# Indexer keys rotated without the root, their bias added apart, loads in buffers of their own and gate work between the relus

## Chip, cores and metric
One Trainium2 chip, 8 cores, each with its own 128 query tokens. Every core runs the same program on its own inputs, without exchange between cores. The metric is the device time of the slowest core in microseconds.

## The reference
A block of a streaming encoder over x (1024 tokens x 1024, float32). After an RMS norm one projection `P = h @ W_in` feeds two mixers:

```
g_log = log_sigmoid(g_lr @ gate_w2 + gate_b) / 16          # gates of gated linear attention
i_k   = rope(layernorm(i_k, idx_k_norm_w, idx_k_norm_b))   # indexer keys, 64 wide
i_q   = rope(i_q)                                          # 4 indexer heads
score = sum_h i_w[h] * relu(i_q[h] . i_k)                  # per query and key
sel   = the 256 best allowed keys of each query            # then softmax attention over them
gla_mixer(g_q, g_k, g_v, g_log, g_r), rmsnorm, silu(r)
x = x + rmsnorm([gla, dsa] @ W_out);  x = x + rmsnorm(W2 relu(W1 rmsnorm(x))^2)
```

The layer norm of the indexer keys takes a mean and a variance over the 64 values of a key. RMS norm's factor `rstd` per token multiplies every projection after the matmul, since the matmul runs on x times the norm's weights.

## The kernel before, in words
Tokens are rolled so that a core's own block is the last (7) of 8 blocks of 128. Weights and activations are split into a high part (float32r, written by ACT's copy: `high`, line 817) and a low part (DVE's or POOL's subtraction: `low`, lines 1255 and 1110), and PE does three matmuls for a product (`three`, lines 368 to 370). Each engine has its own list of instructions in a written order; they meet only by semaphores. SP issues all loads in one queue (lines 309 to 356), each into a raw slot; `load` first waits until the slot's user before it was split.

The start, which the change touches: XT0 to XT3 are x transposed, a quarter each. ACT scales them (`xt_hi`) and squares them, DVE makes `xt_lo` and adds the squares, PE does `small_projection` (U0: gate inputs, indexer keys and indexer weights, line 421) and `late_keys` (the keys and values KD of blocks 7 to 4). PE turns the small projection into rows (line 449) and sums the squares over partitions (line 483). DVE makes `mean_sq` (line 1299), POOL raises it to the power -0.5 (`rstd`, line 1131).

Indexer keys, on DVE: times `rstd` (line 1305), mean, difference, variance, times the norm's weight, four `gates` in between (line 1330), times the root of the variance from POOL (line 1137), plus the bias, rotation into `ik_d` (line 1350), four more `gates`. POOL rotates the indexer queries (lines 1116 to 1123). PE turns both (lines 504 and 508), ACT and DVE split them, and DVE does the low part of KG (the gated attention's keys) before the low part of the indexer keys (line 1370). `indexer_logits` (line 520) follows.

Then comes a loop over 8 half rows: ACT's relu into one of two buffers (line 906), DVE's weighted sum into `scores` (lines 1379 and 1384). A relu waits for the sum two before it. ACT does abs, exp and ln of the gates (lines 863, 866 and 869) partly ahead of the loop, DVE ends them in `log_gates` (line 1360), POOL adds them up in `later` (lines 1148 to 1154), and PE makes cumulative sums from them (line 537). After the last sum DVE begins the threshold search over `scores` (32 steps, line 1396), POOL begins with the low parts of XN0 and DQ0 (line 1110) and then weighs the keys of each block (line 1162), and PE does `gla_keys` and `token_sums` in turns.

```
for j in range(2 * IDX_HEADS):
    act.wait_ge(q["idx_ready"], j + 1)
    if j >= 2:
        act.wait_ge(q["idx_sum"], j - 1)
```

Of the kernel before, what the change touches and what calls it, by code (L numbers as in the profile page):

```python
# [94 lines left out]
RAW_X, RAW_GATE, RAW_OWN, RAW_AT = 6, 7, 8, 9  # L95
FF_RAW_SLOTS = (0, 1, 4, 3, 2, 5)
RAW_SLOT = {"XT2": RAW_X, "XN3": RAW_GATE}
for _i, _n in enumerate(n for n in CHUNKS[:FF_FIRST] if n not in ("XT2", "XN3")):
# [18 lines left out]
def block_program(nc, t_in, out):  # L117
    base = ExitStack()
    with base:
# [176 lines left out]
        def _(sp):  # L296
# [1322 lines left out]
```

## Time and profile before
| | us |
|---|---|
| median of 3 runs | 292.09 (291.55 to 308.92) |
| the profiled execution | 291.44 |
| its span, slowest of 8 cores (core 5) | 289.6 (the cores: 286.5 to 289.6) |
| busy: PE, DVE, ACT, POOL | 259.4, 229.8, 177.4, 106.1 |

The span runs from the first to the last instruction of a core. Busy time of PE is modelled from the starts of its pipelined matmuls. A line number in a row is the line of the kernel before. In a timeline row the bracket at the end says how long the engine idled before it and which instruction ended that.

### The profile page before, as it was taken

How to read it: one execution, taken by the hardware profiler on the slowest of the kernel's cores; microseconds unless marked ns; L12 is line 12 of the kernel's file. 1: busy time of each engine (PE TensorE's matmuls, PEld its weight loads, DVE VectorE, ACT ScalarE, POOL GpSimd, SP SyncE). 2: the span in 40 equal slices, each digit the busy share in tenths (PEclk: the TensorE clock that was granted, in tenths of full speed). 3: DMA queues.
4: the chain of work that ended last, by engine and by line, in shares of the span. 5: the costliest groups of instructions: out<-in, count | busy, mean ns of one | idle time of the engine just before them, and what ended most of it. 6: DMA issues, size and time to landing. Idle time of an engine off the chain costs nothing.

```text
span 289.6 us, 3770 instructions; the slowest of 8 cores (286.5 to 289.6 us)
## 1 busy us (share of the span) xinstructions
PE 259.4 (90%) x1452; PEld 220.2 (76%) x1452; DVE 229.8 (79%) x299; ACT 177.4 (61%) x220; POOL 106.1 (37%) x79
## 2 busy tenths in 40 slices
PE   0379996989999989999999879999999999999991
PEld 0258996979799969986488757888888888888870
DVE  0479959797999999999878686993999788787632
ACT  2788336376844614114679747695988688878700
POOL 0000035322978999699996950033000000000001
PEclk9989999899999999999999999999999999999997
DMA  6994982040074333679667456647499999999201
GB/s 156 306 321 142 318 311 110 1 145 3 0 254 183 146 143 149 193 263 305 256 210 295 148 195 242 251 184 251 167 336 327 301 327 343 354 329 363 95 0 74
DMA packets 10218, 61.54 MB, mean 212 GB/s; under 512 B 1636, under 2 KB 2008, under 8 KB 3416
## 3 DMA queue, kind: packets, MB, share of 16 engines
q1 hardware_dynamic: 10200, 61.30, 61.3%
q8 instruction: 11, 0.18, 0.2%
q14 instruction: 7, 0.06, 0.1%
HBM read 60.77 MB, written 0.52 MB: 212 GB/s over the span
## 4 chain that ended last, share of the span: by engine, by line
PE 57%; POOL 14%; DMA 9%; DVE 8%; ACT 6%; issue 4%; SPq 0%; DVEq 0%; POOLq 0%; ACTq 0%
PE ps L368 16%; PE ps L369 16%; PE ps L370 16%; POOL ring_lo L1110 7%; DMA raw<-in_IQ 6%; PE ps L390 5%; DMA raw<-in_XT 3%; ACT ring_hi L817 2%; DVE ring_lo L1255 2%; PE ps L629 1%; PE ps L757 1%; POOL v_lo L1217 1%; DVE prob L1431 1%; DVE more_lo L1255 1%; POOL ak L1162 1%
## 5 line engine op out<-in xcount | busy, mean ns | idle before, releaser
L817 ACT CAST ring_hi<-raw 128x2048 fp32r<-128x2048 f32 (+1 forms) x32 | 59.6, 1884 | 12.5 <-DMA raw<-in_U 4.6
L1255 DVE TENSOR_TENSOR ring_lo<-raw,ring_hi 128x2048 fp32r<-128x2048 f32 (+1 forms) x23 | 52.4, 2297 | 18.0 <-ACT ring_hi L817 17.9
L368 PE MATMUL ps<-ring_hi,xt_hi 128*128 128x256 f32 (+1 forms) x152 | 45.4, 298 | 4.5 <-DVE gate L1330 2.5
L369 PE MATMUL ps<-ring_lo,xt_hi 128*128 128x256 f32 (+1 forms) x152 | 44.8, 295 | 0.0
L370 PE MATMUL ps<-ring_hi,xt_lo 128*128 128x256 f32 (+1 forms) x152 | 44.6, 294 | 0.0
L1110 POOL TENSOR_TENSOR ring_lo<-raw,ring_hi 128x2048 fp32r<-128x2048 f32 x9 | 42.7, 4755 | 0.5 <-ACT ring_hi L817 0.5
L1231 POOL TENSOR_SCALAR stat<-stat 128x1 f32<-128x1 f32 x3 | 2.4, 804 | 107.7 <-ACT sq_junk L1093 85.8
L1396 DVE TENSOR_SCALAR_CACHE_REDUCE junk<-scores,key 128x1024 bf16<-128x1024 f32 x32 | 40.9, 1280 | 1.1
L368 PEld LDWEIGHTS ps<-ring_hi,xt_hi 128*128 128x128 f32 x152 | 30.0, 197 | 5.8 <-DVE gate L1330 2.7
L1255 DVE TENSOR_TENSOR more_lo<-raw,more_hi 128x2048 fp32r<-128x2048 f32 x12 | 27.2, 2290 | 7.1 <-ACT more_hi L817 7.1
L369 PEld LDWEIGHTS ps<-ring_lo,xt_hi 128*128 128x128 f32 x152 | 30.0, 198 | 0.6
L370 PEld LDWEIGHTS ps<-ring_hi,xt_lo 128*128 128x128 f32 x152 | 30.0, 198 | 0.3
L817 ACT CAST more_hi<-raw 128x2048 fp32r<-128x2048 f32 x12 | 22.7, 1913 | 2.3 <-DMA raw<-in_F_5b 2.0
L421 PE MATMUL ps<-xt_hi,ring_hi 128*116 128x512 f32 x16 | 8.1, 507 | 13.9 <-ACT xt_hi L820 13.9
L368 PE MATMUL ps<-ak_hi,ring_hi 128*128 128x256 f32 x56 | 16.0, 286 | 0.4 <-POOL ak_lo L1164 0.4
L1131 POOL TENSOR_TENSOR rstd<-mean_sq,half_neg 128x8 f32<-128x8 f32 x1 | 1.7, 1655 | 40.0 <-DVE mean_sq L1299 40.0
L368 PE MATMUL ps<-ring_hi,x1t_hi 128*128 128x512 f32 x40 | 16.1, 401 | 0.0
L369 PE MATMUL ps<-ak_lo,ring_hi 128*128 128x256 f32 x56 | 15.8, 283 | 0.0
L370 PE MATMUL ps<-ak_hi,ring_lo 128*128 128x256 f32 x56 | 15.8, 283 | 0.0
L368 PE MATMUL ps<-ring_hi,ht_hi 128*128 128x512 f32 x40 | 15.7, 392 | 0.0
L370 PE MATMUL ps<-ring_hi,x1t_lo 128*128 128x512 f32 x40 | 15.6, 391 | 0.0
L370 PE MATMUL ps<-ring_hi,ht_lo 128*128 128x512 f32 x40 | 15.6, 390 | 0.0
(272 smaller groups left out, 658.5 us busy)
## 6 DMA issues: line engine op xcount, KB each, us to landing
raw<-in_WO SPq DMA_DIRECT2D x4, 1024.0 KB, 4.9
raw<-in_XT SPq DMA_DIRECT2D x3, 1024.0 KB, 7.9
raw<-in_XN SPq DMA_DIRECT2D x3, 1024.0 KB, 4.8
raw<-in_DQ SPq DMA_DIRECT2D x2, 1024.0 KB, 6.4
w_gr<-in_GR SPq DMA_DIRECT2D x2, 1024.0 KB, 8.5
w_gv<-in_GV SPq DMA_DIRECT2D x2, 1024.0 KB, 7.9
raw<-in_F_0a SPq DMA_DIRECT2D x2, 1024.0 KB, 9.2
raw<-in_F_0b SPq DMA_DIRECT2D x2, 1024.0 KB, 6.8
```

The lines of the kernel that those rows point to most:

```text
L368: pe.matmul(out_ap, a_hi, b_hi, start=first, stop=False, skip_group_check=shared)
L369: pe.matmul(out_ap, a_hi, b_lo, start=False, stop=False, skip_group_check=shared)
L370: return pe.matmul(out_ap, a_lo, b_hi, start=False, stop=last, skip_group_check=shared)
L390: m = pe.matmul(ps[:, bank, :], own_t[:, k, :], w[:, i, :], start=(k == 0), stop=(k == KT - 1))
L421: pe.matmul(ps[0:U0_N, hh, :], u_hi[:, k, :], xt_hi[:, k, cols], start=(k == 0), stop=False)
L629: m = pe.matmul(ps[:, 3, cols], at[:, t, rows], v[:, cols], start=(t == 0 and pair == 0), stop=(t == KT - 1 and pair == 1), skip_group_che ...
L757: m = pe.transpose(ps[:, 6 + g % 2, i * P:(i + 1) * P], relu_h[:, g % 2, i * P:(i + 1) * P], ident)
L817: act.copy(split_of(n)[0], raw_of(n)).then_inc(q["w_hi"], 1)
L1110: pool.tensor_tensor(lo, raw_of(n), hi.bitcast(F32), ALU.subtract).then_inc(q["low_g"], 1)
L1162: pool.tensor_tensor(ak[:], ak[:], decay[:, p, :], ALU.mult).then_inc(q["a_weighted"], 1)
L1255: dve.tensor_tensor(lo, raw_of(n), hi.bitcast(F32), ALU.subtract).then_inc(q["low_v"], 1)
L1396: link(dve.tensor_scalar(junk[:], scores[:], thr, None, ALU.is_ge, ALU.add, accum_out=count[:]))
```

## The change
- Each early load has a raw slot of its own (XT1 gets `raw_u`, in the room of `u0_t` and `u0_s`), XT0 comes in two halves with a semaphore of its own for the first, `w_pre` rides at the end of U0, and five small loads become `rows_a` and `rows_b`, stored once per partition in DRAM. The order of the queue changes with that.
- The indexer keys keep the small projection's values without `rstd`: mean and difference are taken from them, the variance is multiplied by `rstd` twice, weight and rotation are applied, and only then `rstd` times the root. The bias is rotated apart on POOL (6 operations of 256 a partition) and added at the end.
- DVE's low part of IQ moves behind the difference, `gates` 2 to 7 move back, and low part KG and both `log_gates` move into the loop of relus. ACT's abs, exp and ln move between the relus. The two relu buffers lie in different regions.
- On PE the order of `late_keys`, `dsa_keys` and the logits changes, with other PSUM banks; both halves of the logits stand together.

```diff
@@ loads (SP)
-            sp.dma_start(w_pre[:], t_in["w_pre"]).then_inc(q["pre_in"], 16)
-            for n in ("U0", "XT0", "KD", "XT1", "XT2"):
+            sp.dma_start(raw[:, 0, 0:KT * U0_N + KT], t_in["U0"]).then_inc(q[f"raw_in{RAW_SLOT['U0']}"], 16)
+            sp.dma_start(raw_of("XT0")[:, 0:S], t_in["XT0"][:, 0:S]).then_inc(q["first_in"], 16)
+            sp.dma_start(raw_of("XT0")[:, S:2 * S], t_in["XT0"][:, S:2 * S]).then_inc(q[f"raw_in{RAW_SLOT['XT0']}"], 16)
+            for n in ("KD", "XT1", "XT2", "XT3"):
                 load(n)
             sp.dma_start(tab[:], t_in["tab"]).then_inc(q["tab_in"], 16)
             sp.dma_start(gate_w2[:], t_in["gate_w2"]).then_inc(q["gate_w_in"], 16)
-            load("XT3")
-            for dst, name, n in ((gate_b, "gate_b", 256), (ik_w, "ik_w", IDX_DIM), (ik_b, "ik_b", IDX_DIM),
-                                 (gla_w, "gla_w", GLA_DV)):
-                sp.dma_start(dst[:], t_in[name].to_broadcast([P, n])).then_inc(q["small_in"], 16)
-            sp.dma_start(w_fpre[:], t_in["w_fpre"]).then_inc(q["small_in"], 16)
             load("IQ")
+            sp.dma_start(rows_a[:], t_in["rows_a"]).then_inc(q["small_in"], 16)
             sp.dma_start(rope_tab[:], t_in["rope"]).then_inc(q["rope_in"], 16)
-            load("KG")
-            free("XT2")
+            sp.dma_start(rows_b[:], t_in["rows_b"]).then_inc(q["small_in"], 16)
+            for n in ("KG", "XN0", "DQ0"):
+                load(n)
+            sp.wait_ge(q["ik_roped"], 1)
             sp.dma_start(cap[:], t_in["cap"]).then_inc(q["cap_in"], 16)
-            for n in ("XN0", "DQ0", "XN1", "DQ1"):
+            for n in ("XN1", "DQ1"):
                 load(n)
@@ PE
             small_projection(0)
-            small_projection(1, lambda: late_keys(0))
+            late_keys(0)
+            small_projection(1)
...
+            late_keys(2, (7, 6))
...
-            late_keys(2)
             pe.wait_ge(q["gate_w_split"], 1)
             pe.wait_ge(q["u0_lo"], 2)
             gate_pair(0)
             gate_pair(1)
+            late_keys(2, (5, 4))
             late_keys(3)
             pe.wait_ge(q["mean_ready"], 1)
             gate_pair(2)
             full_projection("IQ", 3, q["iq_ready"])
-            pe.wait_ge(q["z_ready"], 4)
+            pe.wait_ge(q["kd_evac"], 2)
             dsa_keys(3)
...
+            pe.wait_ge(q["z_ready"], 4)
+            dsa_keys(1)
             pe.wait_ge(q["iq_t_lo"], 1)
-            dsa_keys(1)
...
             pe.wait_ge(q["ik_t_lo"], 2)
-            pe.wait_ge(q["kd_evac"], 4)
+            pe.wait_ge(q["kd_evac"], 6)
             indexer_logits(0)
+            indexer_logits(1)
             dsa_keys(0)
-            indexer_logits(1)
-            pe.wait_ge(q["kd_evac"], 6)
             gla_keys(7)
@@ ACT
-            link(gate_abs(0))
-            link(gate_exp(0))
-            gate_ln(0)
...
-            link(gate_abs(1))
-            link(gate_exp(1))
             for j in range(2 * IDX_HEADS):
                 act.wait_ge(q["idx_ready"], j + 1)
                 if j >= 2:
                     act.wait_ge(q["idx_sum"], j - 1)
-                act.activation(relu_s[:, j % 2, :], ps[:, IDX_BANKS[j % 4], :], ACT.Relu).then_inc(q["idx_relu"], 1)
-                if j == 3:
-                    gate_ln(1)
+                act.activation((relu_a, relu_b)[j % 2][:], ps[:, IDX_BANKS[j % 4], :], ACT.Relu).then_inc(q["idx_relu"], 1)
+                if j in (1, 4):
+                    link(gate_abs(j // 4))
+                elif j in (2, 5):
+                    link(gate_exp(j // 4))
+                elif j in (3, 6):
+                    gate_ln(j // 4)
@@ POOL, behind rstd2
+            pool.wait_ge(q["rope_in"], 16)
+            pool.wait_ge(q["small_in"], 32)
...
+            for t, (same, other, op) in enumerate(((lower, upper, ALU.subtract), (upper, lower, ALU.add))):
+                part = slice(t * half, (t + 1) * half)
+                pool.tensor_tensor(ik_bs[:, :, part], other, sin_i, ALU.mult)
+                link(pool.tensor_tensor(ik_bt[:, :, part], same, cos_i, ALU.mult))
+                m = pool.tensor_tensor(ik_bt[:, :, part], ik_bt[:, :, part], ik_bs[:, :, part], op)
+            m.then_inc(q["ik_bias"], 1)
             pool.wait_ge(q["ik_var"], 1)
@@ DVE, indexer keys
-            low("IQ")
             dve.wait_ge(q["sums_used"], 1)
             dve.tensor_scalar(mean_sq[:], ps[:, 2, 0:NB], 1.0 / D, EPS, ALU.mult, ALU.add).then_inc(q["mean_ready"], 1)
...
+            low("IQ")
             link(dve.tensor_tensor(ik_sq[:], ik_c[:], ik_c[:], ALU.mult))
             link(dve.tensor_reduce(ik_stat[:, 1, :], ik_sq[:], AX.X, ALU.add))
+            dve.wait_ge(q["rstd_ready"], 1)
...
+            link(dve.tensor_tensor(ik_stat[:, 1, :], ik_stat[:, 1, :], rstd[:], ALU.mult))
+            link(dve.tensor_tensor(ik_stat[:, 1, :], ik_stat[:, 1, :], rstd[:], ALU.mult))
...
+            gates(0)
+            gates(1)
+            dve.wait_ge(q["ik_rstd"], 1)
+            link(dve.tensor_tensor(ik_stat[:, 0, :], ik_stat[:, 2, :], rstd[:], ALU.mult))
+            link(dve.tensor_tensor(ik_c[:], ik_c[:], per_block(ik_stat[:, 0, :]), ALU.mult))
+            dve.wait_ge(q["ik_bias"], 1)
+            turned, biased = (v[:].rearrange("p b (c d) -> p b c d", c=1).to_broadcast([P, NB, 2, IDX_DIM]) for v in (ik_c, ik_bt))
+            dve.tensor_tensor(ik_d[:].rearrange("p b (c d) -> p b c d", c=2), turned, biased, ALU.add).then_inc(q["ik_roped"], 1)
+
+            gates(2)
+            gates(3)
@@ DVE, up to and in the loop
-            low("KG")
...
-            log_gates(0)
+            gates(4)
+            gates(5)
...
                     dve.wait_ge(q["idx_sum"], j)
-                    if j == 5:
+                    if j == 2:
+                        gates(6)
+                        gates(7)
+                    elif j == 3:
+                        low("KG")
+                    elif j == 6:
+                        log_gates(0)
+                    elif j == 7:
                         log_gates(1)
```

## Rows read from the trace of the kernel before

**Rows 1.** Cores of the profiled execution: span and granted clock.

```profile
core 3: 286.7 us, clock 0.988
...
core 5: 289.6 us, clock 0.981
```

**Rows 2.** The page's chain of waits, shares by engine, slowest core.

```profile
PE 57%; POOL 14%; DMA 9%; DVE 8%; ACT 6%; issue 4%; SPq 0%; DVEq 0%; POOLq 0%; ACTq 0%
```

**Rows 3.** Timeline, PE, core 3: start us, us, instruction, idle before.

```profile
59.34 0.50 PE L520 MATMUL ps<-ik_hi,iq_s 128*128 128x512 f32 x1 [0.52 <-DVE ik_lo L1370]
```

**Rows 4.** Windows, core 5: length, PE, PEld, DVE, ACT, POOL busy; PEclk; DMA; GB/s.

```profile
36.00:40.00 4.00, 4.00 (x35) 4.00 (x35) 2.47 (x3) 1.91 (x1) 0.00 (x0) 1.00 0.99 373
44.00:48.00 4.00, 2.43 (x21) 2.23 (x19) 3.79 (x9) 1.73 (x3) 1.29 (x1) 1.00 0.34 141
48.00:52.00 4.00, 3.02 (x17) 3.03 (x18) 3.93 (x7) 3.72 (x4) 3.84 (x5) 0.74 0.02 6
52.00:56.00 4.00, 4.00 (x30) 4.00 (x30) 3.93 (x8) 0.20 (x1) 0.95 (x2) 0.83 0.00 0
```

**Rows 5.** Timeline, PE, core 5.

```profile
35.12 1.85 PE L483 MATMUL ps<-tab,sq 128*128 128x1 f32 x16
...
62.21 0.50 PE L520 MATMUL ps<-ik_hi,iq_s 128*128 128x512 f32 x1 [0.51 <-DVE ik_lo L1370]
...
73.74 0.70 PE L537 MATMUL ps<-gate,tab 128*128 128x256 f32 x2 [0.51 <-POOL later L1154]
...
104.61 0.50 PE L368 MATMUL ps<-ring_hi,xt_hi 128*128 128x512 f32 x1 [1.45 <-POOL ring_lo L1110]
```

**Rows 6.** Timeline, DVE, core 5.

```profile
40.56 0.17 DVE L1299 TENSOR_SCALAR mean_sq<-ps 128x8 f32<-128x8 f32 x1
42.57 0.76 DVE L1305 TENSOR_TENSOR ik_c<-ps,rstd 128x256 f32<-128x256 f32 x2 [1.84 <-POOL rstd L1131]
...
47.26 1.66 DVE L1330 SCALAR_TENSOR_TENSOR gate<-ps,rstd,gate_b_sb 128x256 f32<-128x256 f32 x4
...
53.54 1.29 DVE L1350 TENSOR_TENSOR ik_d<-ik_c,ik_sq 128x512 f32<-128x512 f32 x2
...
58.54 2.29 DVE L1255 TENSOR_TENSOR ring_lo<-raw,ring_hi 128x2048 fp32r<-128x2048 f32 x1
...
68.93 1.23 DVE L1360 SCALAR_TENSOR_TENSOR gate<-gate,decay 128x1024 f32<-128x1024 f32 x1
...
73.21 1.57 DVE L1389 TENSOR_TENSOR scores<-scores,cap_sb 128x1024 f32<-128x1024 f32 x1
```

**Rows 7.** Timeline, POOL, core 5.

```profile
46.71 2.05 POOL L1137 TENSOR_TENSOR ik_stat<-ik_stat,half_neg 128x8 f32<-128x8 f32 x1 [3.40 <-DVE ik_stat L1323]
...
51.28 1.67 POOL L1123 TENSOR_TENSOR iq_d<-iq_n,iq_r 128x256 f32<-128x256 f32 x2
...
70.30 1.11 POOL L1152 TENSOR_TENSOR later<-later,gate 128x256 f32<-128x256 f32 x1 [5.25 <-DVE gate L1360]
...
74.17 9.60 POOL L1110 TENSOR_TENSOR ring_lo<-raw,ring_hi 128x2048 fp32r<-128x2048 f32 x2 [0.48 <-ACT ring_hi L817]
83.73 0.74 POOL L1162 TENSOR_TENSOR ak<-ak,decay 128x256 f32<-128x256 f32 x1
...
134.17 2.72 POOL L1126 TENSOR_TENSOR kv_n<-kv_n,key_rot 128x256 f32<-128x256 f32 x1
```

**Rows 8.** Timeline, ACT, core 5.

```profile
36.29 1.91 ACT L817 CAST ring_hi<-raw 128x2048 fp32r<-128x2048 f32 x1 [2.58 <-DMA raw<-in_IQ]
...
48.95 1.06 ACT L863 ACTIVATE decay<-gate 128x1024 f32<-128x1024 f32 x1 [0.22 <-DVE gate L1330]
...
63.04 1.09 ACT L906 ACTIVATE relu_s<-ps 128x512 f32<-128x512 f32 x2 [1.49 <-PE ps L521]
...
82.52 0.48 ACT L820 ACTIVATE ak<-ps,rstd 128x256 f32<-128x256 f32 x1 [2.20 <-PE ps L370]
```

**Rows 9.** Groups by form, DVE, 60 to 75 us: count; busy us, mean ns.

```profile
L1384 DVE SCALAR_TENSOR_TENSOR scores<-relu_s,iw,scores 128x512 f32<-128x512 f32 x6 | 5.4, 893 | 0.5
```

More of the change, by code:

```diff
@@ L93 @@
     LOW_ON[_n] = "V"
[L95 to L98, printed above, removed]
+RAW_X, RAW_GATE, RAW_OWN, RAW_AT, RAW_U = 6, 7, 8, 9, 10
+FF_RAW_SLOTS = (2, 0, 4, 3, 1, 5)
+RAW_SLOT = {"XT1": RAW_U, "XT2": RAW_X, "XN3": RAW_GATE}
+for _i, _n in enumerate(n for n in CHUNKS[:FF_FIRST] if n not in ("XT1", "XT2", "XN3")):
     RAW_SLOT[_n] = _i % RAW_SLOTS
 for _i, _n in enumerate(CHUNKS[FF_FIRST:]):
-    RAW_SLOT[_n] = (3, 2, RAW_OWN, RAW_AT)[_i] if _i < 4 else FF_RAW_SLOTS[(_i - 4) % 6]
+    RAW_SLOT[_n] = (3, 1, RAW_OWN, RAW_AT)[_i] if _i < 4 else FF_RAW_SLOTS[(_i - 4) % 6]
 RAW_BEFORE, RAW_COUNT, _last = {}, {}, {}
@@ L414, in small_projection @@
                     for k in (2 * j, 2 * j + 1):
+                        if k == 0:
+                            pe.wait_ge(q["first_hi"], 1)
+                        elif not part:
+                            pe.wait_ge(q["w_hi"], INDEX[f"XT{j}"] + 1)
                         for hh in range(2):
@@ L429, in late_keys @@
                 w_hi, w_lo = by_k("KD", KT)
-                for p in range(OWN, 3, -1):
+                for p in blocks:
                     bank, side = KD_PLACE[p]
@@ L820, in scaled @@
                 return act.activation(dst, src, ACT.Copy, scale=scale)
+            act.wait_ge(*raw_landed("U0"))
+            act.copy(w_pre[:], raw[:, 0, KT * U0_N:KT * U0_N + KT]).then_inc(q["pre_in"], 1)
             high("U0")
-            act.wait_ge(q["pre_in"], 16)
+            act.wait_ge(q["pre_in"], 1)
             for j in range(4):
                 n = f"XT{j}"
-                act.wait_ge(*raw_landed(n))
                 for i in range(2):
+                    act.wait_ge(*((q["first_in"], 16) if j == 0 and i == 0 else raw_landed(n)))
                     m = scaled(xt_hi[:, 2 * j + i, :], raw_of(n)[:, i * S:(i + 1) * S], w_pre[:, 2 * j + i:2 * j + i + 1])
+                    if j == 0 and i == 0:
+                        m.then_inc(q["first_hi"], 1)
                 m.then_inc(q["w_hi"], 1)
@@ L1331, in gates @@
                                          scalar=rstd[:, p:p + 1], in1=gate_b[:], op0=ALU.mult, op1=ALU.add).then_inc(q["z_ready"], 1)
[L1333 to L1338 removed]
+            link(dve.tensor_tensor(ik_c[:], ik_c[:], per_dim(ik_w), ALU.mult))
             dve.wait_ge(q["rope_in"], 16)
             c4, s4 = (a[:].rearrange("p b (t d) -> p b t d", t=2) for a in (ik_c, ik_sq))
[L1341 removed]
             both = cos_i.rearrange("p b (o d) -> p b o d", o=1).to_broadcast([P, NB, 2, IDX_DIM // 2])
@@ L1345, in _ @@
             link(dve.tensor_tensor(c4, c4, both, ALU.mult))
-            for t, op in enumerate((ALU.subtract, ALU.add)):
-                a, b = (v[:, :, t, :].rearrange("p b (o d) -> p b o d", o=1).to_broadcast([P, NB, 2, IDX_DIM // 2])
-                        for v in (c4, s4))
-                m = dve.tensor_tensor(d5[:, :, :, t, :], a, b, op)
-            m.then_inc(q["ik_roped"], 1)
-            for i in range(4, NB):
-                gates(i)
+            dve.tensor_tensor(c4[:, :, 0, :], c4[:, :, 0, :], s4[:, :, 0, :], ALU.subtract)
+            link(dve.tensor_tensor(c4[:, :, 1, :], c4[:, :, 1, :], s4[:, :, 1, :], ALU.add))
+            gates(0)
[8 more added lines that the diff above has]
+            gates(3)
             def log_gates(half):
@@ L1564, in weight_chunks @@
     small = cols((OFF_GLR, GATE_RANK), (OFF_GLR, GATE_RANK), (OFF_IK, IDX_DIM), (OFF_GLR, GATE_RANK), (OFF_IW, IDX_HEADS))
-    c = {"U0": tiles(small, 0, KT, 0, U0_N)}
+    c = {"U0": np.concatenate([tiles(small, 0, KT, 0, U0_N), w_pre], 1)}
     for name, off in (("IQ", OFF_IQ), ("GQ", OFF_GQ), ("KG", OFF_GK), ("KD", OFF_DK)):
```

97 lines of the change are left out of this document (48 added, 49 removed).

## The prediction
> **What bounds the kernel now.** I read the spans of the cores first, then the shares of the chain of waits, then the timelines of each engine from 30 to 105 us. The spans differ by 3.1 us [rows 1], and the chain runs mostly over PE, then POOL, DMA and DVE [rows 2]. The timelines show why the cores differ. On core 3 the first indexer logit starts at 59.34, on the slowest, core 5, at 62.21 [rows 3, 5]. The lag of 2.9 us stays to the last instruction: 286.7 against 289.6 [rows 1]. So between that point and the end nothing absorbs a delay of all engines together, and what counts is when three things start: PE's cumulative sums (73.74, held 0.51 us by POOL's `later` sums), POOL's low parts (74.17) and DVE's threshold search (after 73.21 plus 1.57) [rows 5 to 7]. After them PE has only small gaps (1.45 us at 104.61, on POOL) [rows 5], and POOL is the pace until then.
>
> **The change, part by part.**
> *Loads.* No raw slot is waited for by XT1, XT3 waits only for U0, two packed rows replace five small transfers, and the first half of XT0 can be used before the second. IQ's weights held ACT for 2.58 us, to 36.29 [rows 8]; by the new order they are at hand long before ACT has emptied `u0`. But PE's sums of squares started at 35.12 [rows 5] behind DVE's additions, DVE's work up to there is the same, and its XT3 part waits for the parts before it, not for the transfer. I take 0.4 us (the w_pre transfer that no longer stands first), between 0 and 0.8. The moved SP waits are covered: `cap` now waits for the rotated keys (about 52), and what queues behind it, XN1, waits for KG's low part anyway (60.83 before [rows 6], about 64.7 after), is used by ACT only past 84, so 15 us hide it. `cap` itself is needed at 71.
> *Squares to mean.* Twelve key matmuls now stand before the 16 sums. PE does 35 such matmuls in 4 us at full clock [rows 4], so 12 cost 1.4. The sums ended at 36.97 (35.12 + 1.85 [rows 5]) and will at 37.5 after the gain of 0.4. DVE took the mean only at 40.56, behind IQ's low part [rows 6]; that part is moved behind it, so the mean is taken at 37.6, 3.0 earlier (on a core with IQ in time, half of that).
> *Mean to rotated keys.* Before, 40.56 to 54.83 (53.54 + 1.29 [rows 6]), 14.3 us. Taken out: the 1.84 us wait for the root, two of four gates (half of 1.66), the bias add (512 wide, 0.8 by the row of two 256-wide operations). Put in: IQ's low part 2.29, three 8-wide products at about 0.2, and subtract and add over half width (0.9, from 0.76 for two 256-wide [rows 6]). Sum 14.4, so keys are rotated at 52.0.
> *POOL's bias.* Six products and sums of 128x256 stand on POOL before the key root and before the rotation of IQ. The free price is 0.74, with DVE at work 1.11 [rows 7]; I take 0.95, so 5.7 with two links 5.9. POOL is free 0.75 after the root (37.6 + 2.0 + 0.75 = 40.35): bias until 46.2, root 2.05 [rows 7] until 48.3, IQ's rotation 4.25 (its stretch before, from the root's end to 52.95) until 52.6. PE is done with key blocks 3 and 2 at 51.7, without the wait of 2.5 us that stands in its 44 to 48 [rows 4]. So it waits for POOL: IQ turned by 53.1, keys by 54.1, key block 1 (24 matmuls, 2.9) and the first logit at 57.0, against 62.21. **Minus 5.2.** Bounds: free POOL prices give 56.1 (then PE is the limit), all at 1.11 give 58.0. KG's low part, which stood between (58.54 to 60.83 [rows 6]), is out of this stretch.
> *The loop of relus.* This is where it is paid. Count from the first relu, 0.83 after the first logit (63.04 against 62.21 [rows 5, 8]). ACT's relus are 0.5 apart, each pass over the gates 1.10 with its link (abs stood at 48.95, in idle time [rows 8]). ACT: relu 0, 1 at 0 and 0.5, abs to 2.1, relu 2, exp to 3.7, relu 3 to 4.3. DVE waits for that relu before its turn, then does KG's low part (2.29) to 6.65 and its sum (0.68) to 7.3. ACT's relu 5 waits for it: to 7.95, exp to 8.95, relu 6 to 9.55. Only then DVE does log-gates 0 (1.23 [rows 6]) to 10.8, the sum (0.89, the mean of [rows 9], POOL working) to 11.7, log-gates 1 to 12.9, last sum to 13.8. POOL's `later` sums end 3.5 after log-gates 1, as before (68.93 + 1.23 to 73.69, row L1152 on [rows 6, 7]): 16.4. From first logit to these sums: 17.2 us; before, 73.69 - 62.21 = 11.5. **Plus 5.7.**
> *PE's clock.* In that wait PE has key block 0 and GLA block 7 to do until 10.6, then idles but for 1 us until 16.4. Before, 2.43 busy us of 4 were followed by granted clocks of 0.74 and 0.83, (0.26 + 0.17) x 4 = 1.7 us lost [rows 4]. I take 1.7, between 0 and 1.75. POOL's first weighing was at 83.73, 10.0 after the `later` sums; by POOL's own work it would be 9.6, by PE's block 6 (evacuated from 82.52, 0.48 [rows 8]) 9.4 + 1.7 = 11.0. **Plus 1.0.**
> *The rest is hidden:* w_pre's copy lies before XT0 lands; ACT's wait for the last score before `own_gla` ends before PE's fourth cumulative bank; the exchange of banks and slots leaves every slot one earlier user.
> Sum: -5.2 + 5.7 + 1.0 = +1.5 on core 5. The fast cores lose more (core 3: -2.3 + 5.7 + 1.0 = +4.4, to 291.1) and draw level. The profiled execution took 291.44 with a span of 289.6; with 1.5 it is **292.9**. It lay 0.65 below the median of the runs (292.09), within their spread.
>
> **Where a rule of the skill bears on it.** One POOL step took 2.72 us against 0.74 [rows 7], while DVE ran a long scan: a whole instruction waited. The Trainium skill, "SBUF — State Buffer", section "Who interferes with whom", says that a VectorE instruction with two SBUF inputs and a GpSimd instruction that reads SBUF exclude each other for a whole instruction. The row agrees; the 1.11 row is milder. Taken to the full on the six steps of the bias, the rule gives 296.5, as rival 1 works out from rows, where the sum by 0.95 a step gives 292.9.
>
> **Rivals.**
> 1. *The bias waits on DVE's instructions* (slower). The first bias step starts inside IQ's low part and waits to its end at about 41.9 (1.55), the other five each behind a DVE step of 0.7: six steps 0.74 + 1.55 + 5 x 1.44 = 9.5, not 5.9. Root, rotation and first logit 3.6 later: 296.5. It decides as soon as IQ's rotation ends past PE's 51.7; each us is then one us at the end. For it the 2.72 row, against it that POOL's IQ rotation beside a busy DVE stretched far less. 15%.
> 2. *The clock stays, POOL's steps are quick.* Logits at 56.1 to 56.6, no 1.0: 291.0 to 291.5. For it: phases of the clock differ. 20%.
> 3. *DVE's search sets the end.* Scores complete at 57.8 + 13.8 = 71.6, 1.5 before 73.1: 289.9. Against it: PE has no gap in which a late start could be made up. 10%.
> 4. *The loop costs nothing*, since the gates and KG fill gaps: the 5.2 arrive whole, 286.2. Against it: the waits on relus and scores stand in the program. 6%.
> 5. *The load edits do nothing* because IQ is late still: high at 38.2, DVE's IQ part starts at 39.7 in the new order, so no cost: the same 292.9, within the forecast.
>
> **Numbers.** The forecast has 46%; the rest, 3%, is unforeseen. Bounds: 56.1 and no clock term give 291.44 - 6.1 + 5.7 = 291.0, 58.0 and 0.5 for the loop give 294.4; to take in rival 3 and most of rival 1 the range is 289.7 to 296.3. Two per cent, about what a measurement tells from no change, is 5.8 us: faster 0.05, same 0.90, slower 0.05.
>
> **What would show it.** Right: first logit at 56 to 58 on every core, spans of the cores within 1.5 us, the last score about 14.6 after the first logit, `later` sums 17 after it, PE's clock under 0.9 there. Wrong: rotated IQ before 51.7 or after 55; log-gates 1 within 10 us of the first logit; PE busy in front of the cumulative sums; or an end that follows the search instead of POOL.

## The result, and the profile after

The changed kernel took 298.06, 298.35 and 298.52 us in its comparable executions, against 291.55 and 292.09 of the kernel before: a ratio of 1.020, 95% interval 1.0169 to 1.0232. The loss is clear of the noise; whether it lies above or below two per cent these executions do not settle. The profiled execution took 298.06 with a span of 296.3, where the one before took 291.44 with 289.6 [rows 1]. So 6.7 us of span were lost, where the forecast had 1.5. In many executions of every kernel the cores of one die, or of both, ran at a lower TensorE clock and took longer; such executions are left out of the comparisons, and where a profile has such cores, only its other cores are read.

The cores of the kernel after, as in [rows 1]:

```profile
core 1: 293.8 us, clock 0.986
...
core 6: 296.3 us, clock 0.979
```

The slowest and the fastest lie 2.5 us apart, less than the 3.1 of before, more than the 1.5 of the forecast. The page's chain of waits, as in [rows 2]:

```profile
PE 42%; POOL 18%; DMA 15%; DVE 11%; ACT 9%; issue 2%; SPq 1%; DVEq 0%; POOLq 0%; ACTq 0%
```

PE's share fell from 57% to 42%, and those of POOL, DMA, DVE and ACT rose. Timeline of POOL, core 6 (start, us, instruction, idle before), as in [rows 7]:

```profile
38.96 1.66 POOL L1142 TENSOR_TENSOR rstd<-mean_sq,half_neg 128x8 f32<-128x8 f32 x1 [38.06 <-DVE mean_sq L1321]
40.69 2.16 POOL L1144 TENSOR_TENSOR rstd<-rstd 128x8 f32<-128x8 f32 x1
42.94 0.55 POOL L1145 TENSOR_SCALAR q_scale<-rstd 128x1 f32<-128x1 f32 x1
43.45 0.20 POOL L1146 TENSOR_TENSOR rstd<-rstd,tab 128x8 f32<-128x8 f32 x1
43.61 0.74 POOL L1155 TENSOR_TENSOR ik_bs<-rows_a_sb,rope_tab 128x256 f32<-128x256 f32 x1
...
47.99 0.80 POOL L1157 TENSOR_TENSOR ik_bt<-ik_bt,ik_bs 128x256 f32<-128x256 f32 x1
48.76 2.12 POOL L1160 TENSOR_TENSOR ik_stat<-ik_stat,half_neg 128x8 f32<-128x8 f32 x1
...
52.94 2.26 POOL L1134 TENSOR_TENSOR iq_d<-iq_n,iq_r 128x256 f32<-128x256 f32 x2
...
73.91 1.59 POOL L1171 TENSOR_TENSOR later<-later,gate 128x256 f32<-128x256 f32 x1
...
76.71 1.58 POOL L1175 TENSOR_TENSOR later<-later,gate 128x256 f32<-128x256 f32 x1
78.38 0.73 POOL L1176 TENSOR_TENSOR later<-later,gate 128x256 f32<-128x256 f32 x1
...
90.24 0.75 POOL L1184 TENSOR_TENSOR ak<-ak,decay 128x256 f32<-128x256 f32 x1 [2.15 <-ACT ak L827]
```

POOL has no idle time from 38.96 to the end of IQ's rotation, and its second step there, eight elements wide, took 2.16 us. DVE, core 6, as in [rows 6]:

```profile
34.26 1.23 DVE L1290 TENSOR_TENSOR sq<-sq,sq_c 128x1024 f32<-128x1024 f32 x1
...
38.64 0.17 DVE L1321 TENSOR_SCALAR mean_sq<-ps 128x8 f32<-128x8 f32 x1 [1.42 <-PE ps L490]
...
40.50 2.29 DVE L1277 TENSOR_TENSOR ring_lo<-raw,ring_hi 128x2048 fp32r<-128x2048 f32 x1
...
71.37 1.22 DVE L1384 SCALAR_TENSOR_TENSOR gate<-gate,decay 128x1024 f32<-128x1024 f32 x1 [0.82 <-ACT relu_a L912]
72.51 0.74 DVE L1415 SCALAR_TENSOR_TENSOR scores<-relu_a,iw,scores 128x512 f32<-128x512 f32 x1
73.35 1.57 DVE L1384 SCALAR_TENSOR_TENSOR gate<-gate,decay 128x1024 f32<-128x1024 f32 x1
...
76.15 1.57 DVE L1420 TENSOR_TENSOR scores<-scores,cap_sb 128x1024 f32<-128x1024 f32 x1
```

IQ's low part (40.50) ends at 42.79, and POOL's eight-wide step that began 0.19 behind it ends at 42.85. The log-gates at 73.35 take 1.57 where they took 1.23 [rows 6], beside POOL's `later` sums. PE, core 6, as in [rows 5]:

```profile
36.76 1.84 PE L490 MATMUL ps<-tab,sq 128*128 128x1 f32 x16
...
55.26 0.99 PE L511 MATMUL ps<-tab,iq_d 128*128 128x128 f32 x4 [2.65 <-POOL iq_d L1134]
...
61.10 0.40 PE L528 MATMUL ps<-ik_hi,iq_s 128*128 128x512 f32 x1
...
75.65 2.65 PE L544 MATMUL ps<-gate,tab 128*128 128x256 f32 x6 [3.12 <-POOL later L1171]
79.16 1.22 PE L544 MATMUL ps<-gate,tab 128*128 128x256 f32 x2 [0.87 <-POOL later L1176]
```

PE waits twice for POOL on this core, and behind both waits its clock is low, as the windows of core 6 show (columns as in [rows 4]):

```profile
56.00:60.00 4.00, 4.00 (x25) 4.00 (x24) 2.77 (x5) 2.50 (x5) 0.00 (x0) 0.65 0.20 77
...
76.00:80.00 4.00, 3.13 (x8) 2.04 (x7) 3.69 (x8) 2.04 (x2) 3.84 (x4) 0.50 0.00 0
80.00:84.00 4.00, 4.00 (x13) 3.24 (x13) 3.79 (x9) 0.60 (x1) 4.00 (x2) 0.66 0.00 0
```

Neither is the same on every core. PE's wait for IQ is 2.65 to 2.68 us on all eight; behind it the granted clock was low on cores 0, 2, 3, 4 and 6 (from the transposes of IQ to the first logit 5.7 to 7.0 us) and full on 1, 5 and 7 (4.2). PE on core 1, and its window, where the matmuls of the transposes take 0.66 instead of 0.99:

```profile
54.77 0.66 PE L511 MATMUL ps<-tab,iq_d 128*128 128x128 f32 x4 [2.68 <-POOL iq_d L1134]
```

```profile
56.00:60.00 4.00, 4.00 (x32) 3.81 (x31) 2.76 (x5) 2.09 (x6) 0.00 (x0) 1.00 0.08 34
```

The transposes of IQ start between 54.4 and 55.8, the first logits between 59.0 and 62.7: most of their spread arises behind this wait. The five cores with the low clock have a mean span of 295.7, the three others 294.4. Core 3, whose first logit is the last, kept its clock at the second wait:

```profile
80.00:84.00 4.00, 3.25 (x15) 2.89 (x16) 3.79 (x9) 0.60 (x1) 4.00 (x2) 1.00 0.00 0
```

With the same marks read on every core, a table of stages can be made. It holds means over the eight cores of each profiled execution (over the four or six cores that can be read for x2, x4 and x5), in us. "IQ" is the start of PE's transposes of IQ, "later" the end of POOL's `later` sums, "weigh" its first weighing.

| kernel | sums start | mean | mean to IQ | IQ to logit | relu 0 to later | later to weigh | weigh to end | span |
|---|---|---|---|---|---|---|---|---|
| before | 35.4 | 39.8 | 14.7 | 5.7 | 10.65 | 10.0 | 206.1 | 287.9 |
| after | 36.6 | 38.5 | 16.6 | 5.4 | 17.35 | 10.9 | 205.8 | 295.2 |
| x1, gates out of the loop | 36.0 | 37.9 | 16.8 | 4.6 | 11.56 | 10.0 | 206.2 | 287.9 |
| x2, bias early | 36.4 | 38.2 | 14.7 | 4.2 | 17.34 | 11.6 | 205.8 | 292.6 |
| x3, both | 36.5 | 38.5 | 14.5 | 4.2 | 11.67 | 10.0 | 205.3 | 285.0 |
| x4, loads only | 34.9 | 38.6 | 14.6 | 5.8 | 10.66 | 10.0 | 205.6 | 286.1 |
| x5, IQ's low part first | 37.2 | 40.0 | 14.7 | 4.2 | 17.34 | 11.2 | 206.3 | 294.4 |
| x6, PE kept busy | 36.5 | 38.4 | 16.6 | 5.4 | 17.38 | 9.4 | 205.5 | 293.3 |
| x7, KG's low part in a gap | 36.8 | 38.7 | 16.6 | 5.0 | 16.60 | 11.3 | 206.2 | 295.1 |
| x11, x3 with the bias in halves | 36.8 | 38.7 | 14.3 | 4.6 | 11.29 | 10.1 | 206.0 | 286.1 |

From before to after: mean -1.3, mean to IQ +1.9, IQ to logit -0.3, loop +6.7, weighing +0.9, end -0.4 (the stretch from the first logit to relu 0, 0.8 before and 0.7 after, has no column). Averaged so, the first logit is not earlier at all: 60.5, against 60.3 before. The end behind the first weighing lies between 205.3 and 206.3 in every row, as the prediction had it; so each us ahead of it is about one of the result.

The runs were taken on more than one chip. The kernel before took 291.5 to 292.6 us beside x1 to x4, x11 and x12, 292.4 to 293.2 beside x5 to x8, and 300.6 to 303.1 beside x9 and x10. Each ratio is to the kernel before on the same chip; where two rows of the table come from different chips, differences below 1 us in the spans carry little. The lengths of the stages carry more (mean to IQ is 16.6 in the changed kernel, x6 and x7).

### The profile page after: what moved, and what is told of

Read it like the earlier page. It is cut to its first block, busy times and chain, and to the rows that moved or that the text cites. A ratio compares the mean times of both kernels' runs of the same rounds, so it can differ in the third digit from the quotient of the medians.

```text
span 296.3 us, 3777 instructions; the slowest of 8 cores (293.8 to 296.3 us)
## 1 busy us (share of the span) xinstructions
PE 263.6 (89%) x1452; PEld 222.2 (75%) x1452; DVE 232.3 (78%) x302; ACT 176.7 (60%) x221; POOL 115.2 (39%) x85
## 4 chain that ended last, share of the span: by engine, by line
PE 42%; POOL 18%; DMA 15%; DVE 11%; ACT 9%; issue 2%; SPq 1%; DVEq 0%; POOLq 0%; ACTq 0%
PE ps L370 11%; PE ps L372 11%; PE ps L371 11%; DMA raw<-in_F_6b 10%; DMA raw_u<-in_XT 5%; POOL ring_lo L1121 5%; DVE ring_lo L1277 4%; PE ps L392 3%; PE ps L544 3%; ACT ring_hi L824 2%; DVE xt_lo L1281 2%; DVE scores L1456 2%; ACT xt_hi L827 1%; POOL v_lo L1239 1%; POOL iq_d L1134 1%
## 5 line engine op out<-in xcount | busy, mean ns | idle before, releaser
L426 PE MATMUL ps<-xt_hi,ring_hi 128*116 128x512 f32 x16 | 7.5, 468 | 9.9 <-ACT xt_hi L827 9.9
```

The source lines that it names most:

```text
L426: pe.matmul(ps[0:U0_N, hh, :], u_hi[:, k, :], xt_hi[:, k, cols], start=(k == 0), stop=False)
```

## The experiments

**x1: the gate work back outside the loop.** Four gates ahead of the root and four behind the rotated keys, ACT's passes and log-gates 0 ahead of the relus; KG's low part stays among them.

```
 ACT, in the loop of relus          DVE, in the loop of sums
-  j 1, 4: gate_abs                 -  j 2: gates(6), gates(7)
-  j 2, 5: gate_exp                 -  j 6: log_gates(0)
-  j 3, 6: gate_ln                  -  j 7: log_gates(1)
+  j 3: gate_ln(1)                  +  j 5: log_gates(1)
```

> The changed kernel with the gate work back where it was before (gates 0 to 3 ahead of the root, 4 to 7 behind the rotated keys, ACT's abs and exp ahead of the loop, log-gates 0 ahead of it and 1 at relu 5); KG's low part stays in the loop. Theory LOOP (the gate work between relus delays POOL's later sums, and the end follows them): log-gates 1 ends about 7.5 us after the first relu instead of 13.2, the later sums 5.7 earlier, PE stays at full clock in front of the cumulative sums, time 298.4 less 5.7 to 7.3, so 291 to 293. Theory SEARCH (the end follows DVE's threshold search): the search starts about 4.4 earlier, 294. Theory LOCK (all of the loss lies ahead of the first logit): no change, 298.

Measured: 291.36 and 291.91 us, ratio to the kernel before 0.9988 (0.9941 to 1.0034). Relu 0 to `later` is 11.56, not 17.35, and the weighing is 10.0 behind, not 10.9. DVE on core 1:

```profile
68.36 1.23 DVE L1385 SCALAR_TENSOR_TENSOR gate<-gate,decay 128x1024 f32<-128x1024 f32 x1 [0.33 <-ACT relu_b L917]
...
72.64 1.57 DVE L1415 TENSOR_TENSOR scores<-scores,cap_sb 128x1024 f32<-128x1024 f32 x1
```

The second log-gates end 3 us ahead of the last step of the scores (72.64), and no longer beside `later`. The gate work in the loop costs 5.8 us there and 0.9 behind it, of 7.3 in the mean of the spans. It also shows the other side: what is left of the change (loads, bias apart, keys without the root, IQ's low part behind the mean, KG's in the loop) gains nothing over the kernel before, 287.9 against 287.9.

**x2: the bias ahead of the mean.** POOL's six steps are done before it waits for the mean, and `rstd2` and `q_scale` behind IQ's rotation.

```
+ pool.wait_ge(*low_done("XT2")); pool.wait_ge(q["squared_act"], 6)
+ (six steps of the bias)
  pool.wait_ge(q["mean_ready"], 1)
  pool.tensor_tensor(rstd[:], mean_sq[:], half_neg[:], ALU.pow)
- (rstd2, q_scale, rstd2; six steps of the bias)
...
  rotate(iq_n ...)
+ (rstd2, q_scale, rstd2)
```

> The changed kernel with POOL's six bias steps ahead of its wait for the mean, where POOL idled for 38 us, and the squares of the root (two 8-wide steps and q_scale) behind IQ's rotation. Theory LOCK (POOL's own queue, held behind DVE's low part of IQ for 2.2 us and 5.2 us of bias long, makes PE wait for the rotated IQ at 55.3 and cools it): IQ is turned at about 52, the keys at 54 when DVE has them, PE has no cold stretch there, the first logit comes at 57.5 instead of 60.9, time 295. Rival KEYS (DVE's key chain is as late as POOL's): the first logit moves by 1.3 or less, 297. Theory LOOP alone: no change, 298.

Measured: 296.73 us in the one comparable execution, with spans of 288.7 to 295.0, against 291.59 to 292.56 of the kernel before on the same chip; 295 was expected. In the profile, on the four cores that can be read: mean to IQ 14.7 instead of 16.6, IQ to logit 4.2 instead of 5.4, first logit at 57.2, which is where the prediction had it for the change itself. The loop is as slow as in the changed kernel (17.34), and the weighing comes 11.6 behind it instead of 10.9. The spans are 291.2 to 294.5, on average 2.6 below the eight of the changed kernel and 3.0 below the same four.

**x3: both edits of x1 and x2 together.**

> Both edits of the two runs above. If the two losses stand one behind the other, their gains add: 9 to 10.5 us, 288 to 289.5, under the kernel before. If the search or the loads keep some of the loss, it stays above 291.

Measured: 289.67 us in one execution, just above the 288 to 289.5 expected, against 291.59 to 292.56 of the kernel before on the same chip. The edits add: 295.2 less 7.3 (x1) less 2.6 (x2) is 285.3, and the mean span is 285.0. The slowest core, 4, shows that the bias ahead of the mean is not free there. POOL:

```profile
32.63 1.72 POOL L1152 TENSOR_TENSOR ik_bt<-rows_a_sb,rope_tab 128x256 f32<-128x256 f32 x1
34.43 1.60 POOL L1153 TENSOR_TENSOR ik_bt<-ik_bt,ik_bs 128x256 f32<-128x256 f32 x1
36.00 1.71 POOL L1151 TENSOR_TENSOR ik_bs<-rows_a_sb,rope_tab 128x256 f32<-128x256 f32 x1
```

and DVE's additions of squares on the same core:

```profile
33.78 1.65 DVE L1290 TENSOR_TENSOR sq_c<-sq_c,sq_d 128x1024 f32<-128x1024 f32 x1
35.47 1.65 DVE L1293 TENSOR_TENSOR sq<-sq,sq_c 128x1024 f32<-128x1024 f32 x1
```

Each lengthens the other, 0.74 to 1.7 and 1.23 to 1.65. The last addition ends at 37.12, PE's sums begin at 37.17, and the mean comes at 39.36. In the mean of the eight cores nothing is lost by it: 38.5, as in the changed kernel.

**x4: the loads alone.** The kernel before with the changed order of loads, the packed rows, the slot for XT1 and XT0 in two halves, and nothing else.

```
- sp: w_pre, U0, XT0, KD, XT1, XT2, tab, gate_w2, XT3, five small rows, IQ, rope, KG
+ sp: U0 (w_pre in it), XT0 in halves, KD, XT1, XT2, XT3, tab, gate_w2, IQ, rows_a, rope, rows_b, KG
```

> The kernel before with the loads of the change alone: raw slots, order of the queue, packed rows, w_pre in U0, XT0 in halves. Theory LOADS-GAIN: no core waits for IQ's weights any more, the cores' spans lie within 1 us of each other, the first logit of the slowest core moves from 62 to 59.5 and the time from 292 to 289. Rival HIDDEN (squares bound it anyway and the cores' spread has another cause): 291.5 to 292.5. Rival LOADS-LOSE (six large transfers at once delay XT1 to XT3): above 293.

Measured on four cores: the mean at 38.6 instead of 39.8, all later stages as before, spans 285.0 to 287.0 where the same cores of the kernel before had 286.7 to 289.3. First logits lie at 58.3 to 59.5 and the four spans 2.0 apart, where 1 was expected. The loads are worth 1 to 2 us here; there is no ratio. PE's sums start only 0.5 earlier, and the mean 1.2, since IQ's low part, which DVE does ahead of the mean in this kernel, begins earlier too. In the changed kernel that part stands behind the mean anyway.

**x5: is it DVE's low part that held POOL's small step?** The changed kernel, with IQ's low part ahead of the wait for the sums.

```
+ low("IQ")
  dve.wait_ge(q["sums_used"], 1)
...
- low("IQ")
```

> The changed kernel with IQ's low part on DVE again ahead of the wait for the sums of squares, so that POOL's first steps after the root no longer meet it. Changed kernel on its slowest core: POOL's step after the root 2.16 us instead of about 0.2, IQ's transposes at 55.26, PE idle 2.65 ahead of them, 298.1 in the profiled execution. Theory 'the step waits on DVE's low part': that step is back under 0.7; the mean is taken up to 0.6 later because DVE is late for it; rotated IQ and the transposes come 1.0 to 1.5 earlier against the mean, first logit 0.5 to 2 earlier, whole time 296.5 to 297.8. Rival 'the small steps are slow by themselves, or behind something else': the step stays at 2 us, the time is 298.1 to 298.9. Rival 'bias steps are each held by DVE': bias from first to last step stays at 5.2 or grows in both orders; if it is held it would be above 7.

Core 0, POOL, and PE behind it:

```profile
41.73 0.56 POOL L1144 TENSOR_TENSOR rstd<-rstd 128x8 f32<-128x8 f32 x1
42.38 0.25 POOL L1145 TENSOR_SCALAR q_scale<-rstd 128x1 f32<-128x1 f32 x1
...
52.09 2.26 POOL L1134 TENSOR_TENSOR iq_d<-iq_n,iq_r 128x256 f32<-128x256 f32 x2
```

```profile
54.40 0.66 PE L511 MATMUL ps<-tab,iq_d 128*128 128x128 f32 x4 [1.70 <-POOL iq_d L1134]
```

2.16 became 0.56, 0.55 became 0.25, and the bias took the same 5.2 us. Mean to IQ is 14.7, IQ to logit 4.2, on each of the six cores that can be read: PE waits 1.4 to 1.7 there, and on none of them did its clock fall. The mean itself is 0.9 later against the sums, DVE being late for it (0.6 was expected). The spans are 0.8 lower on average, on another chip, and there is no ratio; so the experiment shows what lengthened the step, and not what that is worth at the end.

**x6: PE kept busy ahead of the cumulative sums.** 12 matmuls behind GLA block 7 and 6 behind the first pair of sums, of data that nobody uses.

```
  pe.wait_ge(q["z_ready"], 8)
+ for _ in range(12): pe.matmul(ps[:, 3, :], xt_hi[:, 0, 0:P], xt_hi[:, 0, 0:HALF], ...)
...
+ if i == 0:                         # behind the first pair of sums
+     for _ in range(6): pe.matmul(...)   # the same
```

> The changed kernel with 12 extra matmuls of 512 columns on PE after GLA block 7 (in the 3.12 us in which it has nothing to do) and 6 more behind the first pair of cumulative sums, written to a bank that is overwritten later. They compute nothing that is used. Theory 'the clock fell because PE had nothing to do, and this costs what the weighing is late by': granted clock at 76:84 rises from 0.50 and 0.66 to 1.0, cumulative sums after the later sums take 4 us less idle 5.7 instead of 7.3, first weighing 9.5 to 9.9 after the later sums instead of 11.1, whole time 1.2 to 1.7 shorter, 296.4 to 296.9. Rival 'POOL's low parts set the weighing anyway': 9.6 to 10 after, but from the same low parts and whatever the clock, so PE's block 6 early does nothing: time unchanged at 298.1. Rival 'the extra matmuls delay the sums': slower by up to 1 us.

The windows of core 6, and POOL's weighing there:

```profile
76.00:80.00 4.00, 3.39 (x16) 2.65 (x15) 3.79 (x9) 0.60 (x1) 3.92 (x3) 1.00 0.00 0
80.00:84.00 4.00, 4.00 (x25) 3.64 (x24) 3.79 (x9) 2.12 (x6) 4.00 (x2) 1.00 0.30 76
```

```profile
86.48 0.74 POOL L1189 TENSOR_TENSOR ak<-ak,decay 128x256 f32<-128x256 f32 x1 [0.34 <-ACT ak L832]
```

The clock is 1.00 in both, and the weighing is 9.4 behind `later` on all eight cores instead of 10.9. The executions took 295.90 and 297.39, ratio to the kernel before 1.0123 (1.0011 to 1.0236); the mean span fell by 1.9, of which 1.5 is this stage. So a clock lost in a wait costs 1.5 us in this stage, and work that computes nothing gives it back. The ratio alone would not show it: its interval takes in the changed kernel's 1.020.

**x7 and x10: what in the loop costs.** x7 takes KG's low part from turn 3 of the loop to DVE's gap ahead of the transposed IQ; x10 also puts log-gates 0 at turn 5 instead of 6.

```
+ low("KG")                       (x7, x10)
  dve.wait_ge(q["iq_t_hi"], 1)
...
- elif j == 3: low("KG")          (x7, x10)
- elif j == 6: log_gates(0)       (x10)
+ elif j == 5: log_gates(0)       (x10)
```

> The changed kernel with one instruction moved: KG's low part (2.29 us on DVE) stands ahead of the wait for transposed IQ, where DVE is idle for 2.17, and not between the relus. Theory 'the loop is a chain of ACT and DVE through two relu buffers': the last pass of ACT over the gates ends when ACT's own work is done, 8 relus and 6 passes, about 10.2 after the first relu, so log-gates 1 ends at 11.3 to 11.8 instead of 13.15 and the later sums at 15.3 to 15.9 instead of 17.3; whole time 1.4 to 2.0 shorter, 296.1 to 296.7. Rival 'KG's low part fills a time in which DVE waited for ACT anyway': less than 0.5 us. First logit unchanged within 0.3.

> The changed kernel with KG's low part in DVE's gap ahead of the loop, as in the run before, and log-gates 0 behind relu 5 instead of relu 6. In that run ACT had no idle time from relu 0 to relu 7 (60.73 to 70.98 on core 0, eight relus and six passes), and log-gates 1 still ended 12.4 after the first relu, because it stood behind log-gates 0 and the sum of relu 6, which had waited 0.82 for that relu. Theory 'ACT's passes are the floor, DVE's order adds to it': log-gates 1 starts when relu 7 is done, 10.3 after the first relu, and ends at 11.5 to 11.9, the later sums at 15.3 to 15.9 instead of 16.6. Rival 'POOL's first later sum, which then falls beside log-gates 1, stretches both': log-gates 1 at 1.57 and no gain, 16.4 to 16.6. First relu within 0.3 of that run against the mean.

x7 took 298.29 and 298.55, no faster; relu 0 to `later` 16.60, 0.75 less, where 1.4 to 2.0 were expected. ACT, core 0:

```profile
60.73 0.60 ACT L912 ACTIVATE relu_a<-ps 128x512 f32<-128x512 f32 x1 [1.99 <-PE ps L529]
...
69.44 1.05 ACT L880 ACTIVATE decay<-decay 128x1024 f32<-128x1024 f32 x1
70.39 0.59 ACT L912 ACTIVATE relu_b<-ps 128x512 f32<-128x512 f32 x1
```

and DVE:

```profile
69.58 1.23 DVE L1384 SCALAR_TENSOR_TENSOR gate<-gate,decay 128x1024 f32<-128x1024 f32 x1 [0.82 <-ACT relu_a L912]
70.72 0.75 DVE L1414 SCALAR_TENSOR_TENSOR scores<-relu_a,iw,scores 128x512 f32<-128x512 f32 x1
71.57 1.57 DVE L1384 SCALAR_TENSOR_TENSOR gate<-gate,decay 128x1024 f32<-128x1024 f32 x1
```

ACT has no gap from 60.73 to 70.98: eight relus and six passes, 10.25 us. With the passes among the relus this is the least that the loop can take. DVE's log-gates 0, whose input had been ready since 66, waited at its turn for relu 6, and log-gates 1 stood behind it. x10 took that away: on all cores relu 0 to `later` is 15.7, and log-gates 1 ends 12.0 behind relu 0, 0.1 above what was expected. On core 6, whose relu 0 started at 61.63:

```profile
72.05 1.58 DVE L1384 SCALAR_TENSOR_TENSOR gate<-gate,decay 128x1024 f32<-128x1024 f32 x1
```

Its times (305.97 to 306.56) are from another chip, where the kernel before took 300.61 to 303.06. So of the loop's 6.7, KG's low part is 0.75, the place of log-gates 0 is 0.9, and 5.1 are left, which are ACT's passes among the relus and `later` behind them: that last share was not divided further.

**x8, x9, x11, x12: a faster kernel.** All are x3 with KG's low part just ahead of the loop. x8 and x12 are one kernel, with nothing else changed; x9 and x11, one kernel too, have the bias in halves: three steps ahead of the mean, three behind its root.

```
  (x9, x11)
+ bias_half(0)
  pool.wait_ge(q["mean_ready"], 1)
  pool.tensor_tensor(rstd[:], mean_sq[:], half_neg[:], ALU.pow)
+ bias_half(1)
  pool.wait_ge(q["ik_var"], 1)
```

> The kernel with the gate work out of the loop of relus and the bias computed ahead of the mean, with KG's low part moved from the fourth turn of the loop to just ahead of the first. Where it stood it holds relu 5 by 1.86 us; ahead of the loop DVE is idle for 0.94. By the same chain as above the first relu to the later sums should take 10.3 to 10.9 instead of 11.9 (core 5), so spans 0.6 to 1.3 below those of the kernel it is made from (282.9 to 287.9 by core), whole time 287.5 to 289.5. Rival 'the first sums then start late and nothing is gained': 289.7 again. Rival 'as fast as before': 292.

> The kernel with the gate work out of the loop of relus, KG's low part ahead of the loop, the three products behind IQ's rotation, and the bias computed in two halves: three steps ahead of the mean, three behind the root of the mean, where POOL was idle for 4.1 us before the key root. In the kernel it is made from, the first three steps ran beside DVE's sums of squares at 1.6 to 1.76 us each and the root of the mean started 0.62 us after the mean. Theory 'POOL's place for the bias is the two gaps': root at the mean, key root and rotated IQ no later, spans 283 to 287, whole time 287.5 to 289.5 against 291.6 to 293.2 of the kernel before, ratio 0.983 to 0.992. Rival 'three steps behind the root push the key root again': rotated IQ 1 us or more later, whole time 290 to 291. Rival 'the whole gain was the luck of one run': ratio within 0.5% of 1.

> The kernel with the bias in two halves once more, on whatever chip comes. On the chip of its first runs the cores 0 to 3 of both kernels were clocked lower and it was 299.27 against 301.38. Theory 'it is 3 to 4 us faster wherever PE's clock is not held back': 287.5 to 289.7 against 291.6 to 293.2, ratio 0.985 to 0.991. Rival 'the gain is 2 us everywhere': ratio 0.992 to 0.994. Rival 'no gain': 1.0.

> The kernel with the whole bias ahead of the mean once more, beside the one with the bias in two halves. If the half behind the root costs nothing and the mean's root at once gains 0.6 us, this one is 0.3 to 1 us slower than the other; if the step behind the root that meets DVE's low part for IQ (2.76 us seen) decides, it is 0.5 us faster. Ratio to the kernel before 0.985 to 0.993 either way.

x8 had one comparable execution, 289.11 us. In its profile relu 0 to `later` is 11.3 on average over six cores, where 10.3 to 10.9 were expected and x3 has 11.7; but 207.2 us lie behind the weighing there, 0.9 to 1.9 more than in the rows of the table, and why was not looked into. x9 ran on the chip of x10, 299.27 in the median against 301.38, eleven executions of each (298.63 to 300.37, 300.61 to 303.06), 0.7% less, with the lowered clock given at the end for both kernels. x11 took 288.84, 288.86, 289.74 and 289.99 against 291.52, 291.90 and 292.47: **ratio 0.990 (0.9858 to 0.9948)**. So it is faster than the kernel before, by one per cent; the interval leaves open whether 3 to 4 us are gained or only 2. Two of its cores, the first and the slowest:

```profile
core 0: 285.4 us, clock 0.996
...
core 5: 287.1 us, clock 0.984
```

x12's four cores that can be read had 284.3 to 286.5, x11's eight 285.4 to 287.1: the halves gain nothing over the whole bias ahead of the mean. Ahead of the transposes of IQ they do: 14.3 behind the mean, 15.2 in x12. By relu 0 the gain is down to 0.2 (relu 0 is 20.0 behind the mean, against 20.2), and behind the weighing x11 has 206.0 against 205.2. Two rows of x11's core 0 show what takes over, PE's wait for the rotated keys and a relu 0 that starts only when ACT's exp of the gates (57.33 to 58.39) is done, 1.26 behind the first logit instead of 0.83:

```profile
53.36 1.09 PE L515 MATMUL ps<-tab,ik_d 128*128 128x128 f32 x8 [0.35 <-DVE ik_d L1382]
```

```profile
58.42 0.60 ACT L917 ACTIVATE relu_a<-ps 128x512 f32<-128x512 f32 x1
```

The step that now begins behind IQ's low part is one of the bias, and takes 2.77 instead of 0.74 (POOL, core 5):

```profile
41.09 2.77 POOL L1153 TENSOR_TENSOR ik_bs<-rows_a_sb,rope_tab 128x256 f32<-128x256 f32 x1
```

It did not hold up the key root behind it, ahead of which POOL idled 0.51 us for DVE. Whether the version gains more by another place for IQ's low part was not tried.

## Why the prediction was wrong

It had +1.5 us on the slowest core, 292.9 us in all with a range of 289.7 to 296.3; the profiled execution took 298.06. On the slowest cores (5 before, 6 after) its terms came out so:

| term | forecast | measured | from |
|---|---|---|---|
| first logit | -5.2 | -1.1 | 62.21 to 61.10 |
| first logit to `later` | +5.7 | +6.5 | 11.48 to 18.01 |
| `later` to weighing | +1.0 | +1.1 | 10.04 to 11.13 |
| weighing to end | 0 | +0.2 | 205.9 to 206.1 |

**The first logit is the step that failed**, by 4.1 of the 5.2 us missed, in three parts.
- *Squares to mean*, 37.6 forecast, 38.64 measured. The text priced the twelve key matmuls at 1.4 and the loads at 0.4, which from 36.97 makes 37.97, and wrote 37.5: a sum that was not carried through. The sums began 1.3 after DVE's last addition (35.49 to 36.76), and that addition was not earlier by 0.4 on this core but ended 0.5 later than on core 5 before (34.98).
- *Free 0.75 after the root.* From the root's end to the first bias step it was 3.0 (40.62 to 43.61), 2.2 more, the largest miss. The root (1.66 instead of 2.0) and the bias (5.2 instead of 5.9) were shorter than forecast, the other way. The rotation was right (4.3 against 4.25). The row of 2.72 and the rule on it were in the prediction, but laid on the first bias step, in a rival at 15%; x5 shows that the wait fell on the small step that happened to stand there. The six bias steps took 0.74 to 1.19. So rival 1's mechanism was real for one instruction, another than the text named, and neither its price (9.5 for the bias) nor its time (296.5) came true.
- *The clock ahead of the logits.* With POOL late, PE waited 2.65 where 0.9 was forecast, and the granted clock of core 6 was 0.65 in 56 to 60; IQ to logit took 5.84 there, 4.2 on the three cores that kept their clock, and 4.2 in x2, x3 and x5, where PE's wait was shorter. The prediction priced the clock behind the second wait and not behind the first: 1.6 us on this core, 2.8 on core 3, nothing on three others. First logits at 56 to 58 on every core were forecast; they lay at 59.0 to 62.7, and core 3, where the forecast had 291.1, took 295.8.

The term for the rotated keys was wrong too, without effect. Its parts make 14.6, not the 14.4 written, and the last addition, 1024 wide, is not among them; it took 1.64 (52.31 to 53.95), and the keys were rotated 15.3 behind the mean. PE was waiting for IQ until 55.26 anyway.

**The loop** was right in its mechanism and 0.8 short. Log-gates 1 ended 13.15 after relu 0, forecast 12.9; from there to the end of `later` it was 4.2, forecast 3.5, since two of the five POOL sums took 1.59 and 1.58, one beside DVE's log-gates, one beside its addition of the cap. x1 confirms it: 5.8 of the stage and 0.9 of the next vanish with the gate work. How the 5.1 us that x7 and x10 leave are divided between ACT's passes and `later` stays open. Rival 4, by which the loop costs nothing, is refuted by x1.

**PE's clock at the cumulative sums** was right: +1.0 forecast, +1.1 measured, and x6 takes it away. Core 3 of the changed kernel agrees: with the clock at 1.00, its weighing was 9.4 behind `later`.

**The loads** were put at 0.4 us; x4 shows 0.5 at the sums, 1.2 at the mean of squares and 1 to 2 at the end, in the kernel before. Rival 5, by which they do nothing, does not hold on these cores.

**The rest.** That nothing behind the weighing absorbs a delay held in every kernel. Rival 2, a clock that stays and quick POOL steps, had neither. Rival 3, the search, did not set the end: in the changed kernel it began 1.6 us later on core 3 than on core 6 (79.38 and 77.78), and core 3 ended 0.5 earlier; in x6 the scores' last step came as late behind relu 0 as in the changed kernel (14.4), and the spans were shorter. Of the signs named for a wrong forecast one was there on the slowest core, rotated IQ past 55 (55.20).

The lock that the two engines showed is what the Trainium skill describes, "SBUF — State Buffer", section "Who interferes with whom": the two engines share a port pair under an exclusive lock, and a VectorE instruction with two SBUF inputs contends with a GpSimd one that reads SBUF. The rows agree where POOL comes behind a 2.29 us instruction (0.20 to 2.16, 0.74 to 2.77). Where both stream, the rows show a loss on both sides, not a full wait: POOL's 128x256 step 0.74 to 1.6 or 1.7, DVE's 128x1024 step 1.23 to 1.57 or 1.65. In x3 the two together took about 1.7, where one behind the other would be 0.74 + 1.23 = 1.97; there the measurement decides.

## What to carry to other kernels

Where a long two-operand instruction of DVE is moved, list what POOL starts in the time that it now covers, however small: an eight-wide step of 0.20 us became 2.16, on the path. Work put into a loop of two engines through two buffers is paid in full on the engine that has no gap (ACT in x7: 10.25 us of relus and passes), and "between the relus" is no idle time unless the trace shows it as such. Wherever a step makes PE wait, price the clock behind that wait beside the wait itself; here it was 1.6 us on core 6 the first time and 1.5 the second.

## What the runs showed of the hardware

- The clock behind one and the same wait differs from core to core: 2.65 to 2.68 us without work, and then 0.50 on core 3, 0.65 on core 6 and 1.00 on core 1 in the 4 us from 56 on. With waits of 2.65 to 2.82 us there the stage behind was slow on 5 of 8 cores in the changed kernel, on 2 in x1, 5 in x6 and 4 in x7; with 1.4 to 1.7 us, in x5, on none of 6. What decides between the cores was not tested. Behind the waits ahead of the cumulative sums it was 0.50 and 0.66 on core 6; with 18 matmuls put into them it was 1.00, and the stage 1.5 us shorter.
- POOL and DVE lengthen each other as given above; POOL's steps beside DVE's search (one operand) went at 0.73, unhindered.
- One chip granted less clock on cores 0 to 3 than on 4 to 7, in the mean of the four, in every one of 26 executions of three kernels (0.91 to 0.93 against 0.94 to 0.96); there the kernel before took 301.4 instead of 292.
